# Second head group's scaling behind the fifth inverse level, and four early-split weight tiles in the even out-projection

## The edit

In the levels of group 0, VectorE does each `level_done` earlier and the scaling of group 1 later: the last two of the hidden-state mixes and the second half of the decay sums (now a function of its own, `lcm`) go behind level 1, `kq` behind level 3, and `b_scaled`, `k_scaled` and `rq` from between levels 3 and 5 to behind level 5; `b_by_token` goes behind `gq_copied`. TensorE's turns of `b` and `k` move from before `w_and_e(0)` to after `hs(0)` and after `yc(0)`, and `ms(0, 1)` and `xs(0, 2)` ahead of `lora_a` and `v_turned`. GpSimd takes the levels' masks first and `diag` after them. Waits follow: new semaphores for `decay` and `bonus`, another bank for the turned `b`.

For the out-projection, the tiles of the tail of group 1 (`tail_g`, `tail_sq`, `tail_n`, `tail_y`, and `kf1`) are placed outside the weights' memory. So the weights of tiles 2 and 3 are loaded from the middle of the recurrence on. They are split before and within the tail of group 1, and tile 2, too, is begun over six rows of `y`, after `y_turned(1)`. The other mixer's out-projection keeps its order (`OUT_AHEAD` is 2 there).

```diff
--- before.py
+++ after.py
@@ -65,9 +65,9 @@
 
 RWKV_SEMAPHORES = {
     "front_products": "lora_w lora_a v_turned ss rk_summed kq_turned b_turned k_turned",
-    "front_activations": "kk_squared sig_w sig_a decay exps chunk_ends kq_by_token k_by_token",
-    "front_decays": "lc lcm", "front_values": "v_summed v_by_token", "front_norms": "kk_clamped rn2",
-    "front_elements": "ka k rk kq b_scaled k_scaled bonus rq b_by_token",
+    "front_activations": "kk_squared sig_w sig_a exps chunk_ends kq_by_token k_by_token",
+    "front_decays": "lc lcm", "front_decay": "decay", "front_bonus": "bonus", "front_values": "v_summed v_by_token", "front_norms": "kk_clamped rn2",
+    "front_elements": "ka k rk kq b_scaled k_scaled rq b_by_token",
     "front_tails": "a_decayed b_tail k_tail masks_scaled",
     "pair_products": "ab ak aab f", "pair_masks": "ab_masked ak_masked init m0", "inverse_start": "mt_masked mt0 diag",
     "f_copied": "f_copied", "a_level": "a_level", "x": "x", "x_copied": "x_copied", "mx": "mx", "mxt": "mxt",
@@ -298,7 +298,7 @@
         bk = [placed(behind_projections, "bk0", HEADS_BY_DIM), placed(XN, "bk1", HEADS_BY_DIM)]
         kr = [placed(behind_swa_v, "kr0", HEADS_BY_DIM), placed(XN + 8, "kr1", HEADS_BY_DIM)]
         kf0 = [placed(behind_swa_k, "kf0_0", HEADS_BY_TOKEN), placed(Y + 28, "kf0_1", HEADS_BY_TOKEN)]
-        kf1 = [placed(Y + 12, "kf1_0", HEADS_BY_TOKEN), placed(W + 4, "kf1_1", HEADS_BY_TOKEN)]
+        kf1 = [placed(Y + 12, "kf1_0", HEADS_BY_TOKEN), placed(behind_swa_k, "kf1_1", HEADS_BY_TOKEN)]
         btok = [placed(W + 4, "btok0", HEADS_BY_TOKEN), placed(WORK, "btok1", HEADS_BY_TOKEN)]
         ktok = [placed(W + 12, "ktok0", HEADS_BY_TOKEN), placed(WORK + 2 * HB_PAIR, "ktok1", HEADS_BY_TOKEN)]
         vtok = [placed(W + 36, "vtok0", HEADS_BY_TOKEN), placed(WORK + 4 * HB_PAIR, "vtok1", HEADS_BY_TOKEN)]
@@ -312,10 +312,10 @@
         mt_inv = placed(XN + 24, "mt_inv", HEADS_BY_TOKEN)
         a_lev = placed(XN + 28, "a_lev", HEADS_BY_TOKEN)
         akm = placed(SCRATCH + 8, "akm", [P, 2, 2, NC, C])
-        tail_g = placed(W + 12, "tail_g", [P, 2, T])
-        tail_sq = placed(W + 36, "tail_sq", [P, 2, T])
-        tail_n = placed(W + 20, "tail_n", [P, 2, T])
-        tail_y = placed(W + 28, "tail_y", [P, 2, T])
+        tail_g = [placed(W + 12, "tail_g0", [P, 2, T]), placed(XN + 24, "tail_g1", [P, 2, T])]
+        tail_sq = [placed(W + 36, "tail_sq0", [P, 2, T]), placed(behind_projections, "tail_sq1", [P, 2, T])]
+        tail_n = [placed(W + 20, "tail_n0", [P, 2, T]), placed(behind_projections + 4, "tail_n1", [P, 2, T])]
+        tail_y = [placed(W + 28, "tail_y0", [P, 2, T]), placed(XN + 28, "tail_y1", [P, 2, T])]
 
         cum_dram = nc.dram_tensor("cum_dram", [FOX_HEADS, T], F32, kind="Internal").ap()
 
@@ -1103,8 +1103,10 @@
             rows = w_out.rearrange("(k p) c -> p k c", p=P)
             for n, j, slot, _ in out_jobs(st):
                 e.wait_ge(w_ready, n - 1 if j < 2 else n - 3)
-                if st.startswith("even") and j in (2, 3):
-                    seen(e, ("gn_normed", "y_weighted")[j - 2], 1, 1)
+                if st.startswith("even") and j == 2:
+                    seen(e, "h", 0, 1)
+                if st.startswith("even") and j == 3:
+                    seen(e, "y_weighted", 0, 1)
                 loaded = (w_loaded_upper if upper(j) else w_loaded)[slot]
                 for k in (0, DT // 2):
                     first = upper(j) * DT + k
@@ -1138,23 +1140,29 @@
                 return bank[(1, 5)[j]]
             return bank[2 * slot]
 
+        OUT_AHEAD = {"even": 4, "fox": 2}
+
         def out_begin(pe, st, j, begin, end):
 
             n = jobs.phases[st + "out"][0] + j
             if begin == 0:
                 pe.wait_ge(w_ready, n + 1)
-                pe.wait_ge(banks_free, n - 1)
+                if j < 2:
+                    pe.wait_ge(banks_free, n - 1)
+                else:
+                    seen(pe, "y_raw", 1, 0)
             pe.wait_ge(y_ready, DT * mixers[st] + end)
-            product(out_bank_of(st, j, n % 2)[:], n % 2, 0, DT, y_hi, y_lo, begin=begin, end=end)
+            product(out_bank_of(st, j, n % 2)[:], n % 2, upper(j) * DT, DT, y_hi, y_lo, begin=begin, end=end)
 
         def out_tensor(pe, st):
             y0 = DT * mixers[st]
 
             for n, j, slot, _ in out_jobs(st):
-                begun = OUT_BEGUN[st[:-2]] if j < 2 else 0
+                begun = OUT_BEGUN[st[:-2]] if j < (3 if st.startswith("even") else 2) else 0
                 if not begun:
                     pe.wait_ge(w_ready, n + 1)
-                    pe.wait_ge(banks_free, n - 1)
+                    if j >= OUT_AHEAD[st[:-2]]:
+                        pe.wait_ge(banks_free, n - 1)
                 product(out_bank_of(st, j, slot)[:], slot, upper(j) * DT, DT, y_hi, y_lo,
                         (lambda k: pe.wait_ge(y_ready, y0 + k + 1)) if begun else None, begin=begun
                         ).then_inc(job_done, 1)
@@ -1162,7 +1170,8 @@
         def out_scalar(act, st):
             for n, j, slot, ahead in out_jobs(st):
                 if j + 2 < DT:
-                    out_split_hi(act, st, j + 2)
+                    if j + 2 >= OUT_AHEAD[st[:-2]]:
+                        out_split_hi(act, st, j + 2)
                     gain_hi(act, norms[st] + 1, j)
                 else:
                     gain_hi(act, norms[st] + 1, j)
@@ -1173,7 +1182,7 @@
             norm = norms[st] + 1
 
             for n, j, slot, ahead in out_jobs(st):
-                if j + 2 < DT:
+                if OUT_AHEAD[st[:-2]] <= j + 2 < DT:
                     out_split_lo(dve, st, j + 2)
                 dve.wait_ge(job_done, n + 1)
                 nc.vector.tensor_tensor(x[:, ds(j)], out_bank_of(st, j, slot)[:], x[:, ds(j)],
@@ -1502,7 +1511,7 @@
                      "L": lambda a: logits(a, 0), "K": second_logits, "D": denominators, "V": values_lo, "M": mix,
                      "F": lambda k: front[k](), "T": lambda k: lora()}
             for what in ("W0 I0 B0 W1 B1 J2 L0 K0 J3 J4 D0 B5 L1 W5 K1 J6 J7 T1 D1 L2 V0 J8 K2 J9 M0 J10 M1 L3 V1 "
-                         "D2 J11 K3 M2 J12 M3 V2 J13 M4 D3 M5 F0 J14 F1 F3 F2 J15 M6 F4 F5 M7 F6 F7 V3 J16 F8 J17 "
+                         "D2 J11 K3 M2 J12 M3 V2 J13 M4 D3 M5 F0 F11 J14 F1 F3 F2 J15 M6 F4 F5 M7 F6 F7 V3 J16 F8 J17 "
                          "M8 F9 F10 J18 M9 B19").split():
                 parts[what[0]](int(what[1:]))
             rwkv_vector(dve, st, (lambda: (mix(10), mix(11)), lambda: remainder(19)))
@@ -1596,6 +1605,10 @@
 
             return rb(q, 1) if h else bank[2 + q]
 
+        def b_bank(h, q):
+
+            return rb(q, 0) if h else bank[2 + q]
+
         def yz_banks(h, q):
 
             return (rb(q, 0), rb(q, 2)) if h else (rb(0, 1), rb(1, 1))
@@ -1677,12 +1690,17 @@
                 for q in range(2):
                     seen(pe, "b_tail", h, q)
                     seen(pe, "kq_by_token", h, q)
-                    turned(front_bank(h, q), tmp1[:, q]).then_inc(R["b_turned"], 1)
+                    if h:
+                        seen(pe, "gq_copied", 0, q)
+                    turned(b_bank(h, q), tmp1[:, q]).then_inc(R["b_turned"], 1)
 
             def k_turned():
                 for q in range(2):
                     seen(pe, "k_tail", h, q)
-                    seen(pe, "b_by_token", h, q)
+                    if h:
+                        seen(pe, "h_copied", 0, q)
+                    else:
+                        seen(pe, "b_by_token", h, q)
                     turned(front_bank(h, q), tmp4[:, q]).then_inc(R["k_turned"], 1)
 
             return lora_w, lora_a, v_turned, ss, rk_summed, kq_turned, b_turned, k_turned
@@ -1746,6 +1764,8 @@
                     seen(dve, "sig_w", h, q)
                     nc.vector.tensor_tensor_scan(tmp2[q][:], chunk_start[:], kr[h][:, q, 0], 0.0,
                                                  ALU.mult, ALU.add).then_inc(R["lc"], 1)
+
+            def lcm():
                 for q in range(2):
                     seen(dve, "lc", h, q)
                     nc.vector.tensor_tensor(kr[h][:, q, 0], tmp2[q][:], kr[h][:, q, 0], ALU.subtract
@@ -1820,11 +1840,11 @@
                 for q in range(2):
                     seen(dve, "b_turned", h, q)
                     seen(dve, "rn2", h, q)
-                    nc.vector.tensor_tensor(btok[h][:, q], by_chunk(front_bank(h, q)[:]), per_chunk(rn2[h][:, q]),
+                    nc.vector.tensor_tensor(btok[h][:, q], by_chunk(b_bank(h, q)[:]), per_chunk(rn2[h][:, q]),
                                             ALU.mult).then_inc(R["b_by_token"], 1)
 
             return (lc, k_scaling, rk, v_by_token, norm_of_kk, kq, b_scaled, k_scaled, bonus_by_head, rq,
-                    b_by_token)
+                    b_by_token, lcm)
 
         def rwkv_front_pool(pool, st, h):
 
@@ -1920,7 +1940,7 @@
                         pe.wait_ge(banks_free, jobs.phases[st + "out"][0])
```

(71 more changed lines are left out.)

## What the kernel has to compute

```python
# layer 0, mixer
proj = rms_norm(x) @ even_w_in
ya = sliding_window_attention(q, k, v, sinks)
yb = rwkv7_time_mix(hb, ...)
x = x + jnp.concatenate([ya, yb], axis=-1) @ even_w_out

# inside rwkv7_time_mix, per head (state 64 x 64)
kk = k * k_k; kk = kk / max(norm(kk), L2_EPS)
k = k * (1 + (a - 1) * k_a)
decay = exp(-exp(wlog))
def step(state, inp):
    s_kk = einsum('bhij,bhj->bhi', state, kk_t)
    state = state * w_t - s_kk (kk_t * a_t) + v_t k_t
    return state, einsum('bhij,bhj->bhi', state, r_t)
# then a group norm of y per head, + sum(r * k * r_k) * v, times the gate g
```

## Where the time went without the edit

| what | value |
| --- | --- |
| median of the timed runs | 2134.8 us |
| the profiled execution, its time | 2133.81 us |
| the profiled execution, its span | 2131.9 us |
| TensorE busy, over the span | 2090.7 us (98%) |
| VectorE busy | 1437.8 us (67%) |
| ScalarE busy | 849.9 us (40%) |
| GpSimd busy | 751.3 us (35%) |
| chain that ended last, by engine | PE 88%, DVE 7%, ACT 2%, issue 1% |

### Profiler output for the unedited kernel

How to read it: one execution, slowest core, us unless ns; L and a number is a source line. 1 busy time by engine, 2 the same in 40 slices (tenths; PEclk the granted TensorE clock), 3 DMA queues, 4 the chain that set the end, 5 groups by cost and what they waited for, 6 DMA issues and landing times.

```text
span 2131.9 us, 37887 instructions
## 1 busy us (share of the span) xinstructions
PE 2090.7 (98%) x15232; PEld 1811.5 (85%) x15232; DVE 1437.8 (67%) x1748; ACT 849.9 (40%) x1152; POOL 751.3 (35%) x646
## 2 busy tenths in 40 slices
PE   8999999999989999999999999999999999999998
PEld 7989898777887899999788899987776689998977
DVE  7847576679756865656778575766666677575764
ACT  6434243454233433333344342434444344343434
POOL 2233244547433223233443141433333322323343
PEclk9999999999999999999999999999999999999999
DMA  5333333321003333343343343424323232433332
GB/s 159 89 109 103 101 86 88 89 61 40 4 4 100 99 90 109 92 117 85 96 116 89 92 117 89 119 70 111 88 79 89 79 99 80 119 88 107 89 93 89
DMA packets 366507, 192.95 MB, mean 91 GB/s; under 512 B 11038, under 2 KB 363408, under 8 KB 366368
## 3 DMA queue, kind: packets, MB, share of 16 engines
q1 hardware_dynamic: 364128, 185.11, 30.9%
q0 software_dynamic: 2224, 5.86, 0.9%
q10 hardware_dynamic: 16, 0.00, 0.0%
HBM read 188.81 MB, written 2.13 MB: 90 GB/s over the span
## 4 chain that ended last, share of the span: by engine, by line
PE 88%; DVE 7%; ACT 2%; issue 1%; DMA 0%; POOL 0%; ACTq 0%; DVEq 0%; SPq 0%; POOLq 0%
PE bank L468 13%; PE bank L470 13%; PE bank L469 12%; PE bank L633 11%; PE bank L634 11%; PE bank L635 11%; PE bank L1894 3%; PE bank L2544 2%; DVE w_lo L458 2%; PE bank L2546 2%; PE bank L2545 2%; PE bank L1246 1%; PE bank L1248 1%; PE bank L1247 1%; PE bank L2561 1%
## 5 line engine op out<-in xcount | busy, mean ns | idle before, releaser
L458 DVE TENSOR_TENSOR w_lo<-w_raw,w_hi 128x2048 fp32r<-128x2048 f32 (+3 forms) x192 | 393.3, 2049 | 137.9 <-ACT w_hi L453 136.9
L453 ACT CAST w_hi<-w_raw 128x2048 fp32r<-128x2048 f32 (+3 forms) x192 | 281.6, 1467 | 386.7 <-PE bank L635 164.8
L619 POOL TENSOR_TENSOR sums<-w_raw 128x512 f32<-128x512 f32 x68 | 94.9, 1395 | 778.5 <-DMA w_raw<-in_ffn_w_gu_dram 521.6
L468 PE MATMUL bank<-h_hi,w_hi 128*128 128x512 f32 x704 | 275.4, 391 | 2.2 <-DVE w_lo L458 1.9
L469 PE MATMUL bank<-h_hi,w_lo 128*128 128x512 f32 x704 | 274.2, 389 | 0.0
L470 PE MATMUL bank<-h_lo,w_hi 128*128 128x512 f32 x704 | 274.0, 389 | 0.0
L975 DVE SCALAR_TENSOR_TENSOR x<-bank,x 128x512 f32<-128x512 f32 (+1 forms) x96 | 66.3, 690 | 166.8 <-PE bank L470 166.1
L468 PEld LDWEIGHTS bank<-h_hi,w_hi 128*128 128x128 f32 x704 | 132.2, 188 | 35.0 <-issue 5.2
L633 PE MATMUL bank<-t_hi,s_hi 128*128 128x256 f32 x544 | 154.5, 284 | 1.7 <-issue 1.7
L470 PEld LDWEIGHTS bank<-h_lo,w_hi 128*128 128x128 f32 x704 | 132.2, 188 | 27.6
L469 PEld LDWEIGHTS bank<-h_hi,w_lo 128*128 128x128 f32 x704 | 132.2, 188 | 26.3
(11 more groups left out here) (388 smaller groups left out, 5455.9 us busy)
## 6 DMA issues: line engine op xcount, KB each, us to landing
w_raw<-in_ffn_w_gu_dram SPq DMA_DIRECT2D x176, 512.0 KB, 5.1
w_raw<-in_ffn_w_down_dram SPq DMA_DIRECT2D x128, 256.0 KB, 3.1
w_raw<-in_ffn_w_down_dram SPq DMA_DIRECT2D x64, 192.0 KB, 3.2
w_raw<-in_even_w_in_dram SPq DMA_DIRECT2D x40, 256.0 KB, 3.3
w_raw<-in_ple_w_gate_dram SPq DMA_DIRECT2D x16, 512.0 KB, 3.7
w_raw<-in_fox_w_in_dram SPq DMA_DIRECT2D x16, 512.0 KB, 5.0
w_raw<-in_even_w_out_dram SPq DMA_DIRECT2D x16, 256.0 KB, 3.6
w_raw<-in_fox_w_in_dram SPq DMA_DIRECT2D x16, 256.0 KB, 4.3
```

Source lines behind the costliest of these rows:

```text
L453: nc.scalar.copy(w_hi[slot][:, 0:tiles], w_raw[slot][:, 0:tiles]).then_inc(w_hi_ready, 1)
L458: nc.vector.tensor_tensor(w_lo[slot][:, 0:tiles], w_raw[slot][:, 0:tiles], w_hi[slot][:, 0:tiles].bitcast(F32), ALU.subtract).then_inc(w_r ...
L468: nc.tensor.matmul(dst, w[0], hi[:, k], start=k == 0, stop=False)
L619: nc.gpsimd.tensor_tensor(sums[:, 0:4], w[:, 8:12], w[:, 12:16], ALU.add).then_inc(sums_made, 1)
```

## Forecast, written ahead of the run

TensorE was taken to bound the kernel nearly everywhere except two waits; 1.3 to 1.6 us net from the levels plus 4.5 us from the tail, given as 5.5 to 6 us, made 2129.3 us, between 2126 and 2133.5.

## Timing with the edit

Run time stayed within half a per cent, down by 0.37%.

The changed kernel takes 2127.5 us (median of eight runs, 2125.75 to 2128.88) against 2134.8 us before. The ratio is 0.9963, with a 95% interval of 0.9954 to 0.9972, so it is 7.3 us faster, 6 to 10 us by the interval. The execution that was profiled took 2127.06 us with a span of 2125.2 us, 6.7 us less than the one before.

The account below looks back on a forecast made before the run.

Parts of the forecast that it names:

- the levels: Group 0: scaling of b and k leaves VectorE's saturated stretch ahead of level 4, ending this part about 3.5 us earlier.
- the tail: Group 1: 18 matmuls of tile 2 fill TensorE's 3.04 us wait for y_lo; 4.5 us together with the restored clock.
- the clock: Behind the y_lo wait, eight matmuls last 0.63 instead of 0.40 us after idling; about 1.5 us, gone with the gap.
- The turns of b and k: TensorE, 1.09 us each: hidden behind VectorE before, now on TensorE's own path, giving back 2.2 us.
- the moved scaling: VectorE between level 5 and the copy behind gq: fills a little more than the 5.46 us free there.
- All of it is kept: Stages behind the two changed places: bound by TensorE, so the whole 5.5 to 6 us gain remains.
- the front: First half of the change, in group 0: levels about 3.5 us earlier, 2.2 us given back; 1.3 to 1.6 us net.
- The strongest way to a slower kernel: Levels limited by engine hops don't shorten, while turns, gq copy and splits land on the path: 2140 us; slower 0.07.
- the late copy: The gq copy in group 0, landing late on the path in the slower case: 1 us.
- the splits: Two weight splits ahead of the tail's chain in group 1, landing on the path in the slower case: 2.4 us.

## Review

### Why the prediction was right, and where its reasons were wrong

The forecast was faster by 5.5 us, 2129.3 us, within 2126 to 2133.5. Measured were 2127.5 us, 7.3 us faster. The range held it; the forecast was low by 1.8 us. The terms of the forecast, 1.3 to 1.6 us for the levels and 4.5 us for the tail, add up to 5.8 to 6.1 us and not to the 5.5 to 6 us that it named. The main cause of the gain is twofold. In the tail, products that were already possible stand where TensorE idled for 3.04 us, and its clock no longer falls. In the levels, less of VectorE's work is drawn out by GpSimd's beside it, and what level 3 does not need stands behind it. Each half was measured alone: with only the tail and out-projection changed the kernel took 2131.5 us (3.2 us less), with only the levels' orders changed 2130.0 us (4.7 us less).

**The tail, forecast 4.5 us, measured 4.9 us: right in mechanism and nearly in size.** The prediction said that six rows of tile 2 fill TensorE's wait, worth 3.04 us, and that the clock then stays up, worth 1.5 us. TensorE waited 3.04 us for the low half of y. Eighteen matmuls of tile 2 now stand there, and the wait is gone. The slow matmuls behind it (eight by the prediction; seven of 0.63 us and one of 0.53 us by the trace), at a granted clock of 0.50, the lower level of 1.2 GHz, are gone too. With the weights of tiles 2 and 3 split early but tile 2 not begun, the kernel took 2130.9 us: the wait and the slow clock came back, and the stretch from y_raw to the last x tile took 49.2 us against 43.1. With the wait of the kernel before filled by 12 matmuls whose result is thrown away, that stretch fell by 1.5 us, the amount forecast for the clock. The Trainium skill ("TensorE: Matmul & The Clock Gate", "What's actually happening") states that the array's clock has two levels, 1.2 GHz when TensorE has been idle and 2.4 GHz when it has been busy. The traces agree in the levels, 0.50 behind the wait and 1.00 where TensorE has work in it, with the limit that one of six kernels with this wait showed no fall behind it.

**The levels, forecast 3.5 us earlier, measured 3.4 us: right number, wrong reason.** The prediction said that the levels end sooner because the scaling of b and of k, 4.4 us, leaves VectorE's unbroken stretch. With this scaling put back ahead of level 4, and everything else as changed, level 5 ended no later and the kernel took 2126.2 us. This is the step that failed. The traces of the two kernels alone say it as well: the changed one was 3.4 us ahead at the end of level 3, and the scaling had stood behind level 3. What the runs show in its place is overlap with GpSimd, together with the order of VectorE's work ahead of level 3. VectorE's elementwise instructions with two operands in SBUF often take about twice as long beside GpSimd's. The mixes, scans, decay differences, keys, products of r and k, `kq` and the scalings of b, k and r of group 1 sum to 25.8 us of VectorE's time before, and the same instructions sum to 21.8 us after. With GpSimd's order alone changed they sum to 22.6 us, level 5 came 2.1 to 2.8 us earlier, and the kernel took 2132.7 us against 2135.2. Updates with one operand in PSUM stay at 0.67 us either way. In the changed kernel the instructions ahead of the last update of level 3 became 3.0 us shorter, `kq` with its 3.4 us went behind that update, and VectorE, which had not waited there, waited about 2.5 us. No run separates these terms, nor moves the scaling alone in the kernel before, so the share of VectorE's order in the gain is open. The prediction took its prices from rows in which GpSimd was at work (1.52 us for one scaling of k, which took 0.68 us in four other executions, one of them of the same code up to there, with matmuls added to the tail alone) and treated them as the instruction's own. The Trainium skill ("SBUF — State Buffer", "SBUF: two separate sides") states the mechanism: VectorE and GpSimd share one pair of ports, and a VectorE instruction with two SBUF inputs and a GpSimd instruction that reads SBUF exclude each other for a whole instruction. The traces agree: 1.69 against 0.68 us for the same VectorE instruction, beside and without GpSimd. Where the scaling of k took 0.68 us, GpSimd ran beside it and was the longer one, 4.17 us for a pair of masks that takes 2.50 us elsewhere.

**The turns of b and k, forecast to give back 2.2 us: too much.** From level 5 to the first state the changed kernel takes 0.6 us longer. The prediction said that both turns were hidden behind VectorE. That of k was not: `w_and_e` waited for its copy, and began 1.4 us after the end of the first half of level 5. With this turn and its copy alone moved behind `yc` in the kernel before, `w_and_e` began at once and the stretch took 15.1 instead of 15.6 us. The prediction also had the moved scaling reach past the 5.46 us that VectorE had free ahead of its copy behind gq. That was seen rightly: VectorE works from level 5 to that copy without a gap, and TensorE waits 0.8 us. On the other side a stop of TensorE of 1.55 us, put down to issue, went away; nothing foresaw it.

**"All of it is kept", as the stages behind are bound by TensorE: not so.** Between the first state of group 0 and the tail of group 1 the changed kernel lost 1.4 us, part of it in stops of TensorE put down to issue (0.68 us at one place). Over the ten kernels traced this stretch took 68.8 to 70.2 us, also with late weight loads. Why is open. It made the gain at the tail's start 1.35 us, which lies in the 1.3 to 1.6 us forecast for the front. That agreement is luck: the terms behind it are 3.4 gained, 0.6 and 1.4 lost, where 3.5 gained and 2.2 lost were forecast. With the levels' orders alone changed, 3.2 us were left at that place.

**The strongest way to a slower kernel** (levels bound by hops, turns, the late copy and the splits all on the path, 2140 us) did not come about: the splits fit into VectorE's idle time, of which 0.86 us was left before y_raw. One part of it is true, though. VectorE now waits 1.66 and 3.45 us ahead of levels 4 and 5, so the hops between TensorE, ScalarE and VectorE do set the last levels. From level 4 to level 5 they did so before as well, 4.0 us against 4.1.

### What to carry to other kernels

Before an instruction's duration goes into a sum, look at what GpSimd does beside it: the same VectorE instruction with two SBUF operands had two prices here, and moving GpSimd's work, without touching VectorE's order, was worth 2.5 us (1 to 5 us by its interval). Then look where in the order the gain arises: work that stands behind the point where the time is won did not win it. A wait of TensorE of some microseconds can be worth more than its length, since the matmuls behind it may run at the lower clock, 1.5 us here for a wait of 3.04 us; begin a product that is already possible, even if its weights must be split early for it. And before calling work hidden, check what the next instruction waits for: here a buffer's last reader, not the engine that looked busy.

### What was not expected of the hardware

- The price of overlap is not small: 1.75 against 0.74 us for the mix, 1.69 against 0.68 us for the decay difference, the same instructions with the same shapes before and after the change. It can fall on GpSimd instead: its pair of masks took 4.17 us beside VectorE's scalings of k, which kept their 0.68 us, and 2.50 us elsewhere.
- A fall of the granted clock goes with up to 1.5 us more at the same place in kernels with the same code there: the levels with the changed front took 42.55 us at a granted clock of 1.00 from 539.5 to 545 us, 43.56 us where it averaged 0.76 and 44.07 us where it averaged 0.69. One profiled execution is therefore no measure of a change of 1 us; the stretch and its clock have to be read together.
- TensorE stopped for 1.4 to 1.9 us in `hs` of group 1 with nothing but issue named, in every kernel, and for 1.15 to 1.55 us in `yc` of group 0 in those with the front of before. The place and length change with the order of instructions; no run here shows the cause.
